# Masked levels of a gated recurrence: 128 stationary keys against the 64 upper queries of two chunks

## The chip, the cores and the metric

One core of one Trainium2 chip runs the whole kernel. The metric is the device time of one execution in microseconds (us). TensorE is called PE in the profile (PEld are its weight loads), VectorE DVE, ScalarE ACT, GpSimd POOL, SyncE SP.

## What is computed

The kernel is one layer of a decoder for 512 tokens of width 1024: a combined input projection, three groups of token mixers (dilated attention, a gated recurrence, block-sparse attention), an output projection, a gated MLP with a short convolution, a gated embedding and norms, all in float32. The change lies in the gated recurrence, with 4 heads, a key dimension of 128, a value dimension of 64 and chunks of 64 tokens. Cut to what matters:

```python
f = lb + (1 - lb) * sigmoid(z); log_f = log(max(f, 1e-30)); k = (1 - lb) * (1 - sigmoid(z))
b = cumsum(log_f, within the chunk)
attn[i, j] = sum_k q[i, k] * k[j, k] * exp(b[i, k] - b[j, k])   for j <= i, else 0
o = attn @ v + (q * exp(b)) @ S          # S: the state that earlier chunks leave behind
```

## The kernel before, in words

The kernel doesn't carry the state S from chunk to chunk. It forms the whole causal matrix `attn` of 512x512 for each head in levels. On the level of size s, the queries in the upper half of a block of 2s tokens meet the keys in the lower half of the same block. Keys and queries carry the decay up to the boundary between the halves, so a plain product of keys and queries gives the entries of that level. Level 0 is the diagonal; levels 1 to 6 have s = 1, 2, 4, 8, 16, 32 and stay within a chunk of 64 tokens ("masked levels"); level 7 (`HALF_LEVEL`) joins the two chunks of a block of 128, level 8 two blocks, level 9 two pairs of blocks. After each level DVE multiplies the queries and keys by one more factor of decay (`decayed`, L1460 and L1471).

Two heads form a pair. A round is one level of one pair (n = 2 x level + pair), and there are 20 of them. `b_kin` holds the keys and `b_q` the queries, with the key dimension on the 128 partitions and the 2 x 512 tokens of the pair along the free axis. In a masked round (`b_round`, L565) PE takes each of the 16 chunks of 64 tokens by itself: 64 keys are stationary and all 64 queries move. The product of the even chunk goes to partitions 0 to 63 of a score bank, that of the odd chunk to partitions 64 to 127, in the same 64 columns, so the 128x512 bank holds 2 x 8 squares of 64x64. `keep_scores` (L1488) writes them into `b_chunk` (128 x 8 x 64 for each pair): on level 0 multiplied by the mask of the diagonal, on levels 1 to 6 with `copy_predicated`, which overwrites where the level's mask is set. The mask is set where the key lies in the lower and the query in the upper half of a block of 2s:

```python
masks.append((j // (2 * s) == i // (2 * s)) & (j % (2 * s) < s) & (i % (2 * s) >= s))
```

The matmuls of L565 have float32 operands; each of them is two weight loads and two matmuls in the trace. The projections (`products`, L524 to L526) go in three passes of a higher and a lower part, each one matmul of 128x128 stationary and 128x512 moving elements.

The order is written out by hand on each engine. PE runs the 30 units of the input projection (u), eight steps k of three matmuls each, and puts the mixers' work between the steps: in units 8 to 16 two or three rounds stand behind steps k = 1, 4 and 6. Ahead of a round PE waits for the decay multiplication (`qk_ready`) and for the bank to be read (`b_kept`; two score banks alternate). DVE does in a unit, for each round n, first `decayed(n + 1)` and then `keep_scores(n)`; besides that it takes the projection's bank (L1359), and subtracts the weights' higher part (L1303, for the unit two ahead). After the masked levels ACT spreads `b_chunk` into the blocks of `b_att`, from which `b_values` (L599) forms the output. The attention's steps come behind the rounds: a score step (L633, L635) multiplies 128 stationary queries by 128 to 512 moving keys in two single passes.

Of the kernel before, what the change touches and what calls it, by code (L numbers as in the profile page):

```python
# [247 lines left out]
def build(nc, a, out):  # L248
    bias_dram = nc.dram_tensor("bias_table", [HEADS, TABLE], F32, kind="Internal").ap()
    with ExitStack() as ctx:  # L250
# [265 lines left out]
        def _(pe):  # L516
# [31 lines left out]
            def b_round(n):  # L548

                level, pair = n // 2, n % 2  # L550
                if n < 2:
                    pe.wait_ge(bq_ready, 2 * (n + 1))
                    pe.wait_ge(kin_ready, 2 * (n + 1))
                else:
                    pe.wait_ge(qk_ready, n - 1)
                fills = fills_of(n)
                keys, queries = b_kin[:, pair, :], b_q[:, pair, :]
                if fills[-1] >= 2:
                    pe.wait_ge(b_kept, kept_after(fills[-1] - 2))
                bank = score[fills[0] % 2]  # L560
                if level <= MASKED_LEVELS:
                    for c in range(2 * TT):
                        for half in range(2):
                            at = (2 * c + half) * HEAD
                            mm = pe.matmul(bank[half * HEAD:(half + 1) * HEAD, c * HEAD:(c + 1) * HEAD],  # L565
                                           keys[:, at:at + HEAD], queries[:, at:at + HEAD], start=True, stop=True)
                elif level == HALF_LEVEL:
                    for b in range(TT):
                        for hh in range(2):
                            at = hh * SEQ + b * P  # L570
                            mm = pe.matmul(bank[hh * HEAD:(hh + 1) * HEAD, b * HEAD:(b + 1) * HEAD],
                                           keys[:, at:at + HEAD], queries[:, at + HEAD:at + P], start=True, stop=True)
                elif level == HALF_LEVEL + 1:
                    for c in range(TT):
                        at = 2 * c * P
                        mm = pe.matmul(bank[:, c * P:(c + 1) * P], keys[:, at:at + P], queries[:, at + P:at + 2 * P],
                                       start=True, stop=True)
                else:
                    for hh, fill in enumerate(fills):
                        at = hh * SEQ  # L580
                        for jb in range(2):
                            mm = pe.matmul(score[fill % 2][:, 2 * jb * P:2 * (jb + 1) * P],
                                           keys[:, at + jb * P:at + (jb + 1) * P], queries[:, at + 2 * P:at + 4 * P],
                                           start=True, stop=True)
                        if hh == 0:
                            mm.then_inc(b_scored, 1)
                mm.then_inc(b_scored, 1)
# [708 lines left out]
        def _(dve):  # L1296
# [177 lines left out]
            def keep_scores(n):  # L1474
                level, pair = n // 2, n % 2
                for hh, fill in enumerate(fills_of(n)):
                    bank = score[fill % 2]
                    dve.wait_ge(b_scored, fill + 1)
                    if level <= MASKED_LEVELS:
                        if fill >= 2:  # L1480
                            dve.wait_ge(b_kept, kept_after(fill - 2))
                        else:
                            dve.wait_ge(masks_in, 16)
                            dve.wait_ge(table_out, 16)
                        mask = masks[:, level * HEAD:(level + 1) * HEAD].rearrange("p (o i) -> p o i", o=1)\
                            .to_broadcast([P, 2 * TT, HEAD])
                        to, new = b_chunk[:, pair, :, :], bank[:, :].rearrange("p (b i) -> p b i", b=2 * TT)
                        ins = dve.tensor_tensor(to, new, mask, ALU.mult) if level == 0 else dve.copy_predicated(to, mask, new)  # L1488
                    elif level == HALF_LEVEL:
                        for h in range(2):  # L1490
                            ins = dve.tensor_copy(
                                b_att[0:HEAD, 2 * pair + h, 0:TT * P].rearrange("p (b i) -> p b i", b=TT)[:, :, HEAD:P],
                                bank[h * HEAD:(h + 1) * HEAD, 0:TT * HEAD].rearrange("p (b i) -> p b i", b=TT))
                            if h == 0:
                                ins.then_inc(b_kept, 1)
                    elif level == HALF_LEVEL + 1:
                        ins = dve.tensor_copy(b_att[:, 2 * pair:2 * pair + 2, 4 * P:6 * P],
                                              bank[:, :].rearrange("p (h i) -> p h i", h=2))
                    else:
                        ins = dve.tensor_copy(b_att[:, 2 * pair + hh, 6 * P:10 * P], bank[:, :])  # L1500
                    ins.then_inc(b_kept, 1)
# [368 lines left out]
```

## Time and profile before

| | us |
|---|---|
| median of 3 runs | 738.46 (738.03 to 738.59) |
| the profiled execution | 738.44 |
| its span, first to last instruction | 736.7 |
| PE busy (matmuls) | 722.6 (98%) |
| PEld busy (weight loads) | 591.1 (80%) |
| DVE busy | 448.5 (61%) |
| ACT busy | 313.1 (43%) |
| POOL busy | 112.7 (15%) |

Busy time is counted from records. A matmul's record lasts longer than the step from one matmul to the next, since matmuls are pipelined, and the busy share of PE is therefore no measure of how well it is used. The step between the starts of two matmuls tells what one costs. A row of the timeline folds neighbouring equal instructions together (x32), and its duration then runs from the start of the first to the end of the last.

### The profile page before, as it was taken

To read this page: it belongs to the slowest core of one execution; us is meant where nothing else is said; L and a number is where in the kernel's file an instruction comes from. 1 tells how busy PE (TensorE), PEld (TensorE's weight loads), DVE (VectorE), ACT (ScalarE), POOL (GpSimd) and SP (SyncE) were. 2 spreads that over 40 slices of the span, in tenths; PEclk is the share of its full clock that TensorE was granted. 3 is DMA by queue.
4 is the path that set the end of the run, shared out by engine and by line. 5 is a ranking of instruction groups with operands and counts; after the bars stand their busy time and mean duration, and the time that the engine had idled before them with its cause. 6 is when DMAs were issued, how large, how long until landed. Compare 5 with 4: busy or idle time off the path is not lost.

```text
span 736.7 us, 10538 instructions
## 1 busy us (share of the span) xinstructions
PE 722.6 (98%) x3939; PEld 591.1 (80%) x3939; DVE 448.5 (61%) x729; ACT 313.1 (43%) x512; POOL 112.7 (15%) x92
## 2 busy tenths in 40 slices
PE   8999999999999999999999999999999999999995
PEld 6777778878888878788888888888888888888884
DVE  4676678487756735576767677676673333334546
ACT  5782214256665634454333343343432132225734
POOL 1012000026665422201011101101100000000000
PEclk9999999999999999999999999999999999999998
DMA  8423222412322102333332332323315323233202
GB/s 267 141 69 88 79 58 58 116 57 86 87 87 87 59 29 87 113 111 90 91 110 85 106 93 87 113 85 100 100 50 173 113 86 108 86 100 111 91 0 115
DMA packets 117425, 69.44 MB, mean 94 GB/s; under 512 B 2818, under 2 KB 112466, under 8 KB 117386
## 3 DMA queue, kind: packets, MB, share of 16 engines
q1 hardware_dynamic: 115518, 65.65, 30.1%
q10 hardware_dynamic: 1868, 3.26, 1.4%
q8 instruction: 26, 0.43, 0.2%
q14 instruction: 13, 0.11, 0.0%
HBM read 66.77 MB, written 2.13 MB: 94 GB/s over the span
## 4 chain that ended last, share of the span: by engine, by line
PE 91%; DVE 4%; ACT 3%; issue 1%; POOL 0%; DVEq 0%; ACTq 0%
PE bank L524 25%; PE bank L526 24%; PE bank L525 24%; PE bank L853 2%; PE bank L851 2%; PE bank L852 2%; PE bank L565 2%; PE bank L665 2%; PE bank L647 2%; DVE w_lo L1303 2%; PE bank L633 1%; PE bank L635 1%; ACT w_hi L923 1%; DVE x_t L1394 1%; PE bank L599 1%
## 5 line engine op out<-in xcount | busy, mean ns | idle before, releaser
L524 PE MATMUL bank<-h_hi,w_hi 128*128 128x512 f32 x584 | 233.1, 399 | 1.7 <-DVE b_kq L1359 0.9
L526 PE MATMUL bank<-h_hi,w_lo 128*128 128x512 f32 x584 | 227.9, 390 | 0.0
L525 PE MATMUL bank<-h_lo,w_hi 128*128 128x512 f32 x584 | 227.7, 390 | 0.0
L923 ACT ACTIVATE w_hi<-raw 128x1024 fp32r<-128x1024 f32 (+1 forms) x104 | 108.0, 1039 | 269.3 <-PE bank L526 261.2
L1303 DVE TENSOR_TENSOR w_lo<-raw,w_hi 128x1024 fp32r<-128x1024 f32 (+1 forms) x104 | 126.8, 1220 | 106.9 <-ACT w_hi L923 106.7
L524 PEld LDWEIGHTS bank<-h_hi,w_hi 128*128 128x128 f32 x584 | 109.7, 188 | 26.6 <-issue 4.7
L526 PEld LDWEIGHTS bank<-h_hi,w_lo 128*128 128x128 f32 x584 | 109.6, 188 | 23.5
L525 PEld LDWEIGHTS bank<-h_lo,w_hi 128*128 128x128 f32 x584 | 109.8, 188 | 20.8 <-issue 0.5
L1836 POOL TENSOR_SCALAR probs<-probs,row_inv 128x512 f32<-128x512 f32 (+3 forms) x48 | 65.0, 1360 | 139.4 <-DVE row_inv L1553 139.0
L524 PE MATMUL bank<-act_hi,w_hi 128*128 128x512 f32 x176 | 68.6, 389 | 0.0
L526 PE MATMUL bank<-act_hi,w_lo 128*128 128x512 f32 x176 | 68.5, 389 | 0.0
L525 PE MATMUL bank<-act_lo,w_hi 128*128 128x512 f32 x176 | 68.5, 389 | 0.0
L1359 DVE TENSOR_TENSOR scratch<-bank,r_row 128x512 f32<-128x512 f32 x54 | 37.2, 689 | 44.8 <-PE bank L526 43.7
L1844 POOL TENSOR_TENSOR conv_v<-conv_g,conv_v 128x512 f32<-128x512 f32 x22 | 28.3, 1288 | 213.1 <-DVE conv_v L1428 213.1
L1058 ACT ACTIVATE probs<-probs,row_min 128x512 f32<-128x512 f32 (+3 forms) x48 | 27.0, 563 | 35.6 <-DVE row_min L1547 35.3
L1547 DVE CUSTOM_DVE_ANT_0 probs<-bank,bias 128x512 f32<-128x512 f32 (+3 forms) x48 | 23.3, 487 | 27.4 <-PE bank L635 15.9
L526 PEld LDWEIGHTS bank<-act_hi,w_lo 128*128 128x128 f32 x176 | 33.0, 188 | 6.9
L525 PEld LDWEIGHTS bank<-act_lo,w_hi 128*128 128x128 f32 x176 | 33.0, 188 | 6.8
L524 PEld LDWEIGHTS bank<-act_hi,w_hi 128*128 128x128 f32 x176 | 33.0, 188 | 6.8
L928 ACT ACTIVATE h_hi<-x_t,vec_cols 128x512 fp32r<-128x512 f32 x16 | 11.6, 724 | 51.5 <-DVE x_t L1394 51.5
L1066 ACT ACTIVATE probs_t<-bank 128x512 f32<-128x512 f32 (+3 forms) x48 | 20.6, 430 | 9.6 <-PE bank L647 8.9
L647 PE MATMUL bank<-square,probs 128*128 128x128 f32 x120 | 20.9, 272 | 0.0
(233 smaller groups left out, 941.5 us busy)
## 6 DMA issues: line engine op xcount, KB each, us to landing
raw<-in_w_up SPq DMA_DIRECT2D x44, 512.0 KB, 3.7
raw<-in_w_in SPq DMA_DIRECT2D x26, 512.0 KB, 3.8
raw<-in_w_down SPq DMA_DIRECT2D x16, 512.0 KB, 3.4
raw<-in_w_out SPq DMA_DIRECT2D x8, 512.0 KB, 3.3
raw<-in_w_pg SPq DMA_DIRECT2D x8, 512.0 KB, 3.9
bias<-bias_table ACTq DMA_DIRECT2D x6, 512.0 KB, 3.7
raw<-in_w_down SPq DMA_DIRECT2D x8, 384.0 KB, 3.2
x_rows<-in_x SPq DMA_DIRECT2D x4, 512.0 KB, 5.1
```

The lines of the kernel that those rows point to most:

```text
L524: pe.matmul(bank, hi, x_hi, start=first, stop=False)
L525: pe.matmul(bank, hi, x_lo, start=False, stop=False)
L526: return pe.matmul(bank, lo, x_hi, start=False, stop=last)
L647: mm = pe.transpose(turned[n % 2][:, b * P:(b + 1) * P], probs[:, n % PROBS, b * P:(b + 1) * P], flip)
L923: act.activation(w_hi[:, u % SPLIT, 0:nk * ncol], raw[:, u % RAW, 0:nk * ncol], ACT.Copy)\
L1058: act.activation(probs[:, n % PROBS, 0:keys], probs[:, n % PROBS, 0:keys], ACT.Exp, scale=-1.0, bias=row_min[:, n:n + 1], accum_out=row_su ...
L1066: act.activation(probs_t[:, n % TURNED, 0:keys], turned[n % 2][:, 0:keys], ACT.Copy).then_inc(probs_t_ready, 1)
L1303: dve.tensor_tensor(w_lo[:, u % SPLIT, 0:nk * ncol], raw[:, u % RAW, 0:nk * ncol], w_hi[:, u % SPLIT, 0:nk * ncol].bitcast(F32), ALU.subtr ...
L1359: return dve.tensor_tensor(out, bank, r_row[:, :], ALU.mult)
L1547: dve.tensor_tensor_reduce(out=probs[:, n % PROBS, 0:keys], in0=score[n % 2][:, 0:keys], in1=bias[:, pair % 2, head % 2, SEQ - keys:SEQ], ...
L1836: pool.tensor_scalar(probs[:, n % PROBS, 0:keys], probs[:, n % PROBS, 0:keys], row_inv[:, n:n + 1], None, ALU.mult)\
L1844: pool.tensor_tensor(conv_v[:, j % 3, :], conv_g[:, j % 3, :], conv_v[:, j % 3, :], ALU.mult).then_inc(prod_ready, 1)
```

## The change

On levels 1 to 6 a round no longer has 16 matmuls of 64 stationary keys by 64 queries but 8 matmuls of 128 stationary keys (two neighbouring chunks) by 64 queries: of the 128 queries of the two chunks only those in the upper halves of their blocks of 2s, which the masked level needs. They are read with a stride: s elements, then s left out. The products fill all 128 partitions of the same 64 columns of the bank; the first 32 of these columns belong to the even chunk's queries, the other 32 to the odd chunk's. Of each column, the half of the partitions that holds the other chunk's keys is not used. `keep_scores` so needs two `copy_predicated`, each of 64 partitions and 8 x 32 elements, which pick from the bank the columns of their chunk and write the upper queries' places of `b_chunk`. Level 0 stays as it was.

```diff
@@ -558,7 +558,12 @@
                 if fills[-1] >= 2:
                     pe.wait_ge(b_kept, kept_after(fills[-1] - 2))
                 bank = score[fills[0] % 2]
-                if level <= MASKED_LEVELS:
+                if 1 <= level <= MASKED_LEVELS:
+                    s = 1 << (level - 1)
+                    for c in range(2 * TT):
+                        upper = b_q[:, pair, c * P:(c + 1) * P].rearrange("p (b u s) -> p b u s", u=2, s=s)[:, :, 1, :]
+                        mm = pe.matmul(bank[:, c * HEAD:(c + 1) * HEAD], keys[:, c * P:(c + 1) * P], upper, start=True, stop=True)
+                elif level == 0:
                     for c in range(2 * TT):
                         for half in range(2):
                             at = (2 * c + half) * HEAD
@@ -1482,10 +1487,20 @@
                         else:
                             dve.wait_ge(masks_in, 16)
                             dve.wait_ge(table_out, 16)
-                        mask = masks[:, level * HEAD:(level + 1) * HEAD].rearrange("p (o i) -> p o i", o=1)\
-                            .to_broadcast([P, 2 * TT, HEAD])
-                        to, new = b_chunk[:, pair, :, :], bank[:, :].rearrange("p (b i) -> p b i", b=2 * TT)
-                        ins = dve.tensor_tensor(to, new, mask, ALU.mult) if level == 0 else dve.copy_predicated(to, mask, new)
+                        if level == 0:
+                            mask = masks[:, 0:HEAD].rearrange("p (o i) -> p o i", o=1).to_broadcast([P, 2 * TT, HEAD])
+                            ins = dve.tensor_tensor(b_chunk[:, pair, :, :], bank[:, :].rearrange("p (b i) -> p b i", b=2 * TT),
+                                                    mask, ALU.mult)
+                        else:
+                            s = 1 << (level - 1)
+                            for half in range(2):
+                                rows = slice(half * HEAD, (half + 1) * HEAD)
+                                mask = masks[rows, level * HEAD:(level + 1) * HEAD]\
+                                    .rearrange("p (o b u s) -> p o b u s", o=1, u=2, s=s)[:, :, :, 1, :]\
+                                    .to_broadcast([HEAD, 2 * TT, HEAD // (2 * s), s])
+                                to = b_chunk[rows, pair, :, :].rearrange("p c (b u s) -> p c b u s", u=2, s=s)[:, :, :, 1, :]
+                                new = bank[rows, :].rearrange("p (c h b s) -> p c h b s", c=2 * TT, h=2, s=s)[:, :, half, :, :]
+                                ins = dve.copy_predicated(to, mask, new)
                     elif level == HALF_LEVEL:
                         for h in range(2):
                             ins = dve.tensor_copy(
```

PE, unit 9 of the input projection, from the last projection matmuls ahead of a round of level 1 to those behind it (`b_kq` are keys and queries). Before:

```order
L524 MATMUL bank<-h_hi,w_hi 128x512
L525 MATMUL bank<-h_lo,w_hi 128x512
L526 MATMUL bank<-h_hi,w_lo 128x512
L565 MATMUL bank<-b_kq 64x64 x16
L524 MATMUL bank<-h_hi,w_hi 128x512
L525 MATMUL bank<-h_lo,w_hi 128x512
L526 MATMUL bank<-h_hi,w_lo 128x512
```

Now:

```order
L524 MATMUL bank<-h_hi,w_hi 128x512
L525 MATMUL bank<-h_lo,w_hi 128x512
L526 MATMUL bank<-h_hi,w_lo 128x512
L565 MATMUL bank<-b_kq 128x64 x8
L524 MATMUL bank<-h_hi,w_hi 128x512
L525 MATMUL bank<-h_lo,w_hi 128x512
L526 MATMUL bank<-h_hi,w_lo 128x512
```

Eight matmuls with 128 stationary columns stand where sixteen with 64 stood; nothing has changed its place (in the trace each of them is two rows).

DVE, units 8 and 9, the rounds of levels 1 and 2 (`b_chunk` are the kept scores; `b_kq` the decay multiplications; `b_gate` and `w_lo` belong to the projection). Before:

```order
L1488 COPY_PREDICATED b_chunk<-masks,bank 128x512
L1359 TENSOR_TENSOR b_gate<-bank,r_row 128x512
L1303 TENSOR_TENSOR w_lo<-raw,w_hi 128x1024
L1471 TENSOR_TENSOR b_kq<-b_kq,b_f 128x2x512
L1488 COPY_PREDICATED b_chunk<-masks,bank 128x512
L1471 TENSOR_TENSOR b_kq<-b_kq,b_f 128x2x512
L1488 COPY_PREDICATED b_chunk<-masks,bank 128x512
```

Now:

```order
L1503 COPY_PREDICATED b_chunk<-masks,bank 64x256 x2
L1364 TENSOR_TENSOR b_gate<-bank,r_row 128x512
L1308 TENSOR_TENSOR w_lo<-raw,w_hi 128x1024
L1476 TENSOR_TENSOR b_kq<-b_kq,b_f 128x2x512
L1503 COPY_PREDICATED b_chunk<-masks,bank 64x256 x2
L1476 TENSOR_TENSOR b_kq<-b_kq,b_f 128x2x512
L1503 COPY_PREDICATED b_chunk<-masks,bank 64x128x2 x2
```

Each masked write has become two of half the partitions and half the elements; the decay multiplication behind it stands where it stood. Lines behind the edit have moved by 5 (L1303 is now L1308), and the masked write from L1488 to L1503.

## Rows read from the trace of the kernel before

**Rows 1.** The page, parts 1 and 2: busy us, and the granted clock in 40 slices.

```profile
PE 722.6 (98%) x3939; PEld 591.1 (80%) x3939; DVE 448.5 (61%) x729; ACT 313.1 (43%) x512; POOL 112.7 (15%) x92
...
PEclk9999999999999999999999999999999999999998
```

**Rows 2.** The page, part 4: the chain that ended last, by engine and by line.

```profile
PE 91%; DVE 4%; ACT 3%; issue 1%; POOL 0%; DVEq 0%; ACTq 0%
PE bank L524 25%; PE bank L526 24%; PE bank L525 24%; PE bank L853 2%; PE bank L851 2%; PE bank L852 2%; PE bank L565 2%; PE bank L665 2%; PE bank L647 2%; DVE w_lo L1303 2%; PE bank L633 1%; PE bank L635 1%; ACT w_hi L923 1%; DVE x_t L1394
```

**Rows 3.** The waits of PE from 55 us on: total, times, longest.

```profile
PE bank L633 <- DVE row_min L1547: 1.0, 1, 1.0
PE bank L524 <- DVE b_kq L1359: 0.9, 1, 0.9
PE bank L539 <- POOL sumsq L1814: 0.4, 1, 0.4
PE bank L524 <- DVE x_t L1394: 0.2, 1, 0.2
```

**Rows 4.** The timeline of PE: start us, duration us, line, operation.

```profile
73.61 0.40 PE L526 MATMUL bank<-h_hi,w_lo 128*128 128x512 f32 x1
73.94 1.15 PE L565 MATMUL bank<-b_kq 128*64 128x64 f32 x32
75.02 0.50 PE L524 MATMUL bank<-h_hi,w_hi 128*128 128x512 f32 x1
75.36 0.40 PE L525 MATMUL bank<-h_lo,w_hi 128*128 128x512 f32 x1
...
108.40 1.15 PE L565 MATMUL bank<-b_kq 128*64 128x64 f32 x32
...
109.82 0.39 PE L525 MATMUL bank<-h_lo,w_hi 128*128 128x512 f32 x1
```

**Rows 5.** The timeline of PEld (weight loads) in the same round.

```profile
73.94 1.01 PEld L565 LDWEIGHTS bank<-b_kq 128*64 128x64 f32 x32 [0.36 <-issue]
```

**Rows 6.** The timeline of PE about a round of the half level (L571).

```profile
112.79 0.39 PE L526 MATMUL bank<-h_hi,w_lo 128*128 128x512 f32 x1
113.11 0.69 PE L571 MATMUL bank<-b_kq 128*64 128x64 f32 x16
...
114.06 0.39 PE L525 MATMUL bank<-h_lo,w_hi 128*128 128x512 f32 x1
```

**Rows 7.** The timeline of PE about a round of level 8 (L576).

```profile
119.91 0.39 PE L526 MATMUL bank<-h_hi,w_lo 128*128 128x512 f32 x1
120.14 1.05 PE L576 MATMUL bank<-b_kq 128*128 128x128 f32 x8
...
121.26 0.40 PE L525 MATMUL bank<-h_lo,w_hi 128*128 128x512 f32 x1
```

**Rows 8.** Groups by shape, 127 to 130 us: a round of the last level (L582).

```profile
L582 PE MATMUL bank<-b_kq 128*128 128x256 f32 x8 | 1.9, 378 | 0.0
```

**Rows 9.** The timeline of PEld, then PE, about a score step of the attention.

```profile
169.98 0.19 PEld L635 LDWEIGHTS bank<-k_lo,q_both 128*128 128x128 f32 x1
170.09 0.19 PEld L524 LDWEIGHTS bank<-h_hi,w_hi 128*128 128x128 f32 x1
170.20 0.19 PEld L525 LDWEIGHTS bank<-h_lo,w_hi 128*128 128x128 f32 x1
...
170.04 0.28 PE L635 MATMUL bank<-k_lo,q_both 128*128 128x128 f32 x1
```

**Rows 10.** DVE by shape, 60 to 112 us, and its timeline at the half level.

```profile
L1488 DVE COPY_PREDICATED b_chunk<-masks,bank 128x512 f32<-128x512 int32 x12 | 8.9, 738 | 5.3 <-PE bank L565 5.3
...
117.32 0.87 DVE L1491 COPY b_att<-bank 64x256 f32<-64x256 f32 x2
```

**Rows 11.** Busy us (instructions) of PE, PEld, DVE, ACT, POOL, 60 to 110; then DVE's timeline.

```profile
60.00:110.00 50.00, 50.00 (x593) 39.36 (x592) 35.84 (x40) 9.27 (x11) 0.95 (x1) 1.00 0.24 67
...
106.09 1.22 DVE L1471 TENSOR_TENSOR b_kq<-b_kq,b_tot 128x1024 f32<-128x1024 f32 x1
```

## The prediction

> **What bounds the kernel now.** I began with the busy table and the slices. TensorE is busy for 722.6 us of a span of 736.7 us, and its clock is granted at nine tenths or more in every slice but the last [rows 1]; so the full 2.4 GHz level holds in the stretch that the change touches. The chain that ended last lies on PE for 91%, and the line of the masked rounds (L565) is in it by name with 2% [rows 2]. The reader is to see two things there: TensorE is the bound, and the edited matmuls are on the path and not beside it.
>
> Busy time says little about a pipelined engine, so I next asked what PE waits for. After 55 us it waited four times for another engine, together 2.5 us, and never ahead of or within a changed round [rows 3]. The engine is fed without a gap, so what a round costs is read from how far it pushes the next projection matmul back. An unedited projection matmul starts 0.23 us after the one before it. In the round at 73.94 us the last of them before the round starts at 73.61, and the second one behind it at 75.36 [rows 4]. I take the second because the first one's record starts early and is longer than usual (0.50 us), which hides a part of the cost. From 73.61 to 75.36 is 1.75 us; two ordinary steps of 0.23 are 0.46; the round costs **1.29 us**. All fourteen rounds of L565 look alike in the timeline: from its first matmul to the second projection matmul behind it this round takes 1.42 us, and the last one, at 108.40, takes 1.42 as well [rows 4]. Twelve of them are changed (six levels, two pairs): 15.5 us of PE time are at stake.
>
> **What those 1.29 us consist of.** A float32 matmul of the program is two instructions in the trace, so the 16 matmuls of a round are 32 rows, each with a weight load of its own. Their weight loads span 1.01 us for 32, one lasting 0.138 us, hence (1.01 - 0.138)/31 = 0.028 us from one to the next [rows 5]; the matmuls give (1.15 - 0.222)/31 = 0.030 [rows 4]. The half level next door has 16 such instructions of the same shape, and by the same reading costs 114.06 - 112.79 - 0.46 = 0.81 us [rows 6]. The two together separate a slope and a constant: (1.29 - 0.81)/16 = 0.030 us an instruction, and 1.29 - 32 x 0.030 = 0.33 us fixed for a round that uses the array in two halves of 64 columns.
>
> The whole-array rounds are the model for the new form. Level 8 has 8 instructions of 128 stationary and 128 moving columns: 121.26 - 119.91 - 0.46 = 0.89 us, which is 8 x 0.111 with nothing fixed left over [rows 7]. So the change **removes** the fixed 0.33 us of each round and 16 of its 32 instructions; what matters is the price of the 16 that stay.
>
> **The price of one new instruction.** It loads 128 columns and streams 64. Streaming: a round of the last level has 8 instructions of 256 moving columns in 1.9 us, one lasting 0.378, hence (1.9 - 0.378)/7 = 0.217 us each [rows 8]; that is 0.85 ns a column, and 64 columns are 0.054 us. That is the lower bound, which holds if the weight load hides behind other work. The upper one is 0.111 us, if the load sets the pace. Level 8 can't tell these apart, because 128 moving columns also stream in 128 x 0.85 = 0.108 us. The score step of the attention can. There, two matmuls of 128 columns go through in a single pass: 512 columns of that kind take 0.23 us, so 128 take 0.06. Yet the weight loads start at 169.98, 170.09 and 170.20: 0.11 us apart, although the matmul between them has only 0.06 us of streaming [rows 9]. A load of 128 columns waits for the one before it. The same shape of load (128*128, 128x128, 0.19 us) is what the new form issues, so I take **0.111 us**.
>
> The Trainium skill offers another figure: "TensorE: Matmul & The Clock Gate", section Back-to-back issue gap, gives about 81 ns for each pair of weight load and matmul at 128 columns in a sustained stream. By it a round would cost 16 x 0.081 = 1.30 us and the change nothing. The same page, section LDWEIGHTS (loading the stationary operand), has a load take its columns over 1.2, so 107 ns for 128, and by that the sum would be 12 x (16 x 0.107 - 1.29) = +5.1 us. The load starts of this trace are 110 ns apart, on the side of the second rule; no row shows 81.
>
> **The sum.** New round: 16 x 0.111 = 1.78 us. Old round: 1.29 us. Difference +0.49 us, twelve times: **+5.9 us**. The bounds: with 0.054 us an instruction the round is 0.86 us, -0.43 us, in all -5.1 us; with 0.108 it is 1.73 and the sum +5.3.
>
> **The stride.** The moving operand now takes every second run of 1 to 32 elements. No row before has a matmul with a strided moving operand. The lower end is no cost. For the other end I take twice the streaming, 0.108 us instead of 0.054: that is still no more than the load's 0.111, so it costs nothing either. It must be slower than half speed to show; that is a rival below. I take nothing, since the load leaves 0.057 us of room in each instruction.
>
> **VectorE.** A masked write of 128x512 takes 0.738 us [rows 10]. It becomes two of 64x256 elements. The nearest row with such a pair is the half level's two copies of 64x256 out of the bank: 0.87 us for both [rows 10]. So +0.13 us a round, +1.6 us of DVE in all; the bounds are 0, and 0.74 more if a strided element costs double. DVE is busy 35.84 of the 50 us from 60 to 110 and has waited 5.3 us for L565 before these very writes [rows 10, 11]. What is queued behind them is the next decay multiplication (L1471), for which PE waits. The tightest place that I found is at 106.09: it ends at 107.31, and the round that needs it begins at 108.40 [rows 4, 11], 1.1 us to spare, and the round ahead of it now lasts 0.49 us longer. So 0.13 us is covered there and costs nothing; were that cover gone, it would be up to 1.6 us. The mask wait, the waits on the two score banks and the number of increments stay the same, and no DMA moves; SP, ScalarE and GpSimd keep their instructions. Their work falls due later by PE's delay and gains slack.
>
> **Does the shift reach the end?** Everything behind the rounds follows PE: three of the four waits after 55 us stand behind work that PE itself feeds, and the fourth (0.9 us) lies ahead of the first round [rows 3]. I see no later wait for something that runs on its own clock, so all 5.9 us arrive. The profiled execution took 738.44 us (span 736.7 us and 1.7 us around it), 0.02 below the median of the runs shown, 738.46. So 738.44 + 5.9 = **744.3 us**.
>
> **Rivals.** (1) *The loads hide* (faster). Weight loads run ahead and only streaming counts: 0.054 us an instruction, and the fixed 0.33 us goes. For it: in the projections loads of 0.19 us vanish behind matmuls of 0.23 us. Against it: in [rows 9] there is less streaming than load and the load's pace shows. It decides as soon as the step between instructions is under 1.29/16 = 0.081 us. Full effect -5.1 us: 733.3 us. Chance 0.05. (2) *Half hidden* (no change). The step lies midway between the bounds, 0.082 us: 1.31 us a round, +0.02, in all +0.3 us: 738.7 us. For it only that the two bounds lie this far apart; against it [rows 9]. Chance 0.05. The skill's 81 ns would be this case. (3) *The stride stalls the array* (slower than forecast). A moving operand read at a quarter of its speed takes 4 x 0.054 = 0.216 us in each instruction; were it so in all levels, the round would be 3.46 us, +2.17, in all +26 us: 764.5 us; in the two rounds of level 1 alone, where single elements are read, 2 x 16 x (0.216 - 0.111) = +3.4 us: 747.7 us. No row speaks for it, none excludes it. Chance 0.05. (4) *VectorE becomes late*: with 0.74 us more a round in twelve rounds against the waits it has, some 2 to 3 us would reach PE, 747 us. Against it: the cover counted above, to which the slower rounds add. Chance 0.04. That the edit does not do what it says is excluded by the order of instructions: each round has 8 matmuls of 128x64 for 16 of 64x64.
>
> **How the numbers follow.** The forecast has 0.81, rival 1 0.05, rival 2 0.05, rivals 3 and 4 together 0.09. A measurement of this kernel tells about 0.2% (1.5 us) from no change. Its own range is +5.1 to +5.9 us for the step between 0.107 and 0.111, and about 1 us on either side for records rounded to 0.01 us and for waits further on. The 8-in-10 range need reach no farther than that and a little to rivals 3 and 4: 742.0 to 747.0 us. Faster 0.05, same 0.05, slower 0.90.
>
> **What would show it right or wrong.** Right: L565 has 12 groups of 16 rows 128*128 128x64 whose weight loads start 0.11 us apart; from the last projection matmul before a round to the second behind it 2.24 us instead of 1.75; PE's waits after 55 us unchanged; the writes of b_chunk in pairs, about 0.87 us together, and DVE still waiting for L565 before most of them. Wrong: steps near 0.055 or 0.08 us (rivals 1 and 2), a step that grows at the low levels (rival 3), or a PE wait for b_kq or b_chunk ahead of a round (rival 4). A gap of full size in the rounds with an unchanged total would mean that a later stage was not bound by PE after all.

## The result and the profile after

The changed kernel takes 744.4 us (median of 4 runs, 744.07 to 744.63) against 738.36 us (4 runs, 738.03 to 738.59) for the kernel before: a ratio of 1.0082, 95% interval 1.007 to 1.0094. It is **slower by 6.0 us**. The forecast was 744.3 us.

The page of the changed kernel: span, busy us of each engine, and the granted clock in 40 slices.

```profile
span 742.6 us, 10166 instructions
...
PE 728.4 (98%) x3747; PEld 601.0 (81%) x3747; DVE 453.3 (61%) x741; ACT 313.2 (42%) x512; POOL 112.6 (15%) x92
...
PEclk9999999999999999999999999999999999999998
```

The span grew by 742.6 - 736.7 = 5.9 us and PE's busy time by 728.4 - 722.6 = 5.8, with 192 matmul records fewer (3747 for 3939). The clock is where it was. Fewer matmuls and more time: what a matmul costs has changed, and not how many there are. The chain that ended last, by engine and by line, shows where:

```profile
PE 91%; DVE 4%; ACT 3%; issue 1%; POOL 0%; DVEq 0%; ACTq 0%
PE bank L524 24%; PE bank L525 24%; PE bank L526 23%; PE bank L565 3%; PE bank L856 2%; PE bank L858 2%; PE bank L857 2%; PE bank L670 2%; PE bank L652 2%; DVE w_lo L1308 2%; PE bank L638 1%; PE bank L640 1%; ACT w_hi L928 1%; DVE x_t L1399
```

The shares are the old ones [rows 2], but L565 is there with 3% instead of 2%. PE's waits from 55 us on (total, times, longest) are the same four with the same sizes as in [rows 3]; the lines have only moved by 5 behind the edit:

```profile
PE bank L638 <- DVE row_min L1562: 1.0, 1, 1.0
PE bank L524 <- DVE b_kq L1364: 0.9, 1, 0.9
PE bank L539 <- POOL sumsq L1829: 0.4, 1, 0.4
PE bank L524 <- DVE x_t L1399: 0.2, 1, 0.2
```

So nothing downstream took the delay up, and nothing added to it. The timeline of PE about one round (start, duration, line, operation), to be read as [rows 4]:

```profile
70.65 0.40 PE L526 MATMUL bank<-h_hi,w_lo 128*128 128x512 f32 x1
70.88 1.89 PE L565 MATMUL bank<-b_kq 128*128 128x64 f32 x16
72.59 0.47 PE L524 MATMUL bank<-h_hi,w_hi 128*128 128x512 f32 x1
72.90 0.39 PE L525 MATMUL bank<-h_lo,w_hi 128*128 128x512 f32 x1
```

From the last projection matmul before the round to the second one behind it is 72.90 - 70.65 = 2.25 us; two ordinary steps of 0.23 off, the round costs 1.79 us instead of 1.29. The 16 matmuls step by (1.89 - 0.275)/15 = 0.108 us on average (0.275 is the median record of one). The average hides two sizes: the first step is 0.058 us, since the first load was done ahead of the round, and the fourteen others are 0.110 to 0.113 us. This round is level 1, where single elements are read. The last of the twelve, level 6 with runs of 32, is the same to 0.01 us:

```profile
113.55 0.40 PE L526 MATMUL bank<-h_hi,w_lo 128*128 128x512 f32 x1
113.78 1.89 PE L565 MATMUL bank<-b_kq 128*128 128x64 f32 x16
...
115.80 0.39 PE L525 MATMUL bank<-h_lo,w_hi 128*128 128x512 f32 x1
```

The weight loads (PEld) of the first of these rounds run through without a gap into those of the projection; the load behind the sixteen starts at 72.56, and the one behind that 0.11 us later:

```profile
70.65 1.99 PEld L565 LDWEIGHTS bank<-b_kq 128*128 128x128 f32 x16
72.56 0.19 PEld L524 LDWEIGHTS bank<-h_hi,w_hi 128*128 128x128 f32 x1
72.67 0.19 PEld L525 LDWEIGHTS bank<-h_lo,w_hi 128*128 128x128 f32 x1
```

(72.56 - 70.88)/15 = 0.112 us from one load to the next: the first goes ahead beneath the projection's matmul, the fifteen others and the one behind them follow each other (the second load starts with the first matmul, at 70.88). Twelve rounds at +0.50 us are 6.0 us, the whole difference.

On VectorE the pair of masked writes is in two sizes. First the timeline: two rounds of levels 1 and 2, one of level 3, one of level 6. Then the group of all 24 (busy us, mean ns, and the idle time ahead with what ended it):

```profile
73.34 1.47 DVE L1503 COPY_PREDICATED b_chunk<-masks,bank 64x256 f32<-64x256 int32 x2
...
82.25 1.47 DVE L1503 COPY_PREDICATED b_chunk<-masks,bank 64x256 f32<-64x256 int32 x2
...
85.78 0.87 DVE L1503 COPY_PREDICATED b_chunk<-masks,bank 64x256 f32<-64x256 int32 x2 [0.81 <-PE bank L565]
...
112.52 0.89 DVE L1503 COPY_PREDICATED b_chunk<-masks,bank 64x256 f32<-64x256 int32 x2
```

```profile
L1503 DVE COPY_PREDICATED b_chunk<-masks,bank 64x256 f32<-64x256 int32 x24 | 12.8, 533 | 8.8 <-PE bank L565 8.7
```

The pairs take 0.87 to 0.91 us from level 3 on, as the copies of [rows 10] do, but 1.47 to 1.49 on levels 1 and 2. DVE still waited 8.7 us for L565 ahead of them.

### The profile page after: what moved, and what is told of

It reads as the page before. It is cut to its first block, busy times and chain, and to the rows that moved or that the text cites. A ratio compares the mean times of both kernels' runs of the same rounds, so it can differ in the third digit from the quotient of the medians.

```text
span 742.6 us, 10166 instructions
## 1 busy us (share of the span) xinstructions
PE 728.4 (98%) x3747; PEld 601.0 (81%) x3747; DVE 453.3 (61%) x741; ACT 313.2 (42%) x512; POOL 112.6 (15%) x92
## 4 chain that ended last, share of the span: by engine, by line
PE 91%; DVE 4%; ACT 3%; issue 1%; POOL 0%; DVEq 0%; ACTq 0%
PE bank L524 24%; PE bank L525 24%; PE bank L526 23%; PE bank L565 3%; PE bank L856 2%; PE bank L858 2%; PE bank L857 2%; PE bank L670 2%; PE bank L652 2%; DVE w_lo L1308 2%; PE bank L638 1%; PE bank L640 1%; ACT w_hi L928 1%; DVE x_t L1399 1%; PE bank L604 1%
## 5 line engine op out<-in xcount | busy, mean ns | idle before, releaser
L1308 DVE TENSOR_TENSOR w_lo<-raw,w_hi 128x1024 fp32r<-128x1024 f32 (+1 forms) x104 | 126.8, 1220 | 106.1 <-ACT w_hi L928 106.0
L565 PEld LDWEIGHTS bank<-b_kq 128*128 128x128 f32 x192 | 23.3, 191 | 1.0
```

Source lines behind the costliest of these rows:

```text
L565: mm = pe.matmul(bank[:, c * HEAD:(c + 1) * HEAD], keys[:, c * P:(c + 1) * P], upper, start=True, stop=True)
L1308: dve.tensor_tensor(w_lo[:, u % SPLIT, 0:nk * ncol], raw[:, u % RAW, 0:nk * ncol], w_hi[:, u % SPLIT, 0:nk * ncol].bitcast(F32), ALU.subtr ...
```

## Experiments

Two theories of where the 6.0 us come from stood at the start. Mine: the weight load of 128 columns sets the pace of a new matmul, and the old form was cheap because two halves of the array worked side by side, at the price of a fixed 0.33 us. The rivals: streaming with its stride is the cost, or VectorE's longer writes are.

### pe_only: the matmuls alone

```diff
-                            for half in range(2):
-                                rows = slice(half * HEAD, (half + 1) * HEAD)
...
-                                new = bank[rows, :].rearrange("p (c h b s) -> p c h b s", c=2 * TT, h=2, s=s)[:, :, half, :, :]
-                                ins = dve.copy_predicated(to, mask, new)
+                        mask = masks[:, level * HEAD:(level + 1) * HEAD].rearrange("p (o i) -> p o i", o=1)\
+                            .to_broadcast([P, 2 * TT, HEAD])
+                        to, new = b_chunk[:, pair, :, :], bank[:, :].rearrange("p (b i) -> p b i", b=2 * TT)
+                        ins = dve.tensor_tensor(to, new, mask, ALU.mult) if level == 0 else dve.copy_predicated(to, mask, new)
```

> Only the matmuls of the change; the masked write stays one copy_predicated of 128x512, so the wrong columns of the bank are kept on levels 1 to 6. My theory (the +6.0 us lie in the weight loads of PE, the split write on VectorE is covered): the same as the full change, 744.4 us within 0.5, PE step 0.108 to 0.111 us, DVE busy some 5 us less. Rival (VectorE's longer writes cost part of the time): 1 to 5 us less than the full change.

744.54 us (4 runs; ratio to before 1.0085, 1.0069 to 1.01). The whole cost is there without the split writes. The group of masked writes, still of 128x512, waits for L565 longer than any before:

```profile
L1493 DVE COPY_PREDICATED b_chunk<-masks,bank 128x512 f32<-128x512 int32 x12 | 8.9, 742 | 12.2 <-PE bank L565 12.2
```

12.2 us of idle time ahead of twelve writes, against 8.7 with the writes split. The split writes are busy for 12.8 - 8.9 = 3.9 us more; that came out of VectorE's waiting (3.5 us less of it), and none of it reached PE. The rival on VectorE is out.

### half_queries: half the queries, but 64 keys

```diff
                     for c in range(2 * TT):
-                        upper = b_q[:, pair, c * P:(c + 1) * P].rearrange("p (b u s) -> p b u s", u=2, s=s)[:, :, 1, :]
-                        mm = pe.matmul(bank[:, c * HEAD:(c + 1) * HEAD], keys[:, c * P:(c + 1) * P], upper, start=True, stop=True)
+                        for half in range(2):
+                            at = (2 * c + half) * HEAD
+                            upper = b_q[:, pair, at:at + HEAD].rearrange("p (b u s) -> p b u s", u=2, s=s)[:, :, 1, :]
+                            mm = pe.matmul(bank[half * HEAD:(half + 1) * HEAD, c * HEAD:c * HEAD + HEAD // 2],
+                                           keys[:, at:at + HEAD], upper, start=True, stop=True)
```

> One part of the change alone: only the upper queries move, read with the stride, but the stationary operand stays 64 keys of one chunk in one half of the array (16 matmuls of 64 stationary and 32 moving columns a round), and the masked write is one of 128 partitions x 256 elements. Everything is computed. My theory (the weight loads set the pace, here 64 columns in each of two halves): the round costs 1.29 us as before, 738.4 us within 0.5. Rival (streaming sets the pace): 32 columns stream in half of 0.054 us, so in two halves a step of 0.014 instead of 0.030 us, -0.5 us a round, 732.4 us. If the stride costs something, it is over 738.9.

737.86 us (10 runs, 737.53 to 738.26; ratio 0.9994, 0.9984 to 1.0003): no difference that can be told. The timeline of PE about a round:

```profile
67.02 0.40 PE L526 MATMUL bank<-h_hi,w_lo 128*128 128x512 f32 x1
67.34 1.12 PE L567 MATMUL bank<-b_kq 128*64 128x32 f32 x32
...
68.73 0.40 PE L525 MATMUL bank<-h_lo,w_hi 128*128 128x512 f32 x1
```

The weight loads (PEld) of the same round:

```profile
67.34 1.01 PEld L567 LDWEIGHTS bank<-b_kq 128*64 128x64 f32 x32 [0.37 <-issue]
```

(1.12 - 0.223)/31 = 0.029 us a step with 32 moving columns, against 0.030 with 64 [rows 4] (a record lasts 0.223 us here), and the loads span 1.01 us for 32 in both [rows 5]. So in the old form too it isn't streaming that sets the step. The round costs 68.73 - 67.02 - 0.46 = 1.25 us. Half the streaming is worth at most 0.04 us in a round. The stride, read here too, costs nothing.

### move32 and move128: less and more streaming behind a load of 128

```diff
-                        upper = b_q[:, pair, c * P:(c + 1) * P].rearrange("p (b u s) -> p b u s", u=2, s=s)[:, :, 1, :]
-                        mm = pe.matmul(bank[:, c * HEAD:(c + 1) * HEAD], keys[:, c * P:(c + 1) * P], upper, start=True, stop=True)
+                        upper = b_q[:, pair, c * P:c * P + HEAD].rearrange("p (b u s) -> p b u s", u=2, s=s)[:, :, 1, :]
+                        mm = pe.matmul(bank[:, c * HEAD:c * HEAD + HEAD // 2], keys[:, c * P:(c + 1) * P], upper, start=True, stop=True)
```

> The changed kernel with 32 instead of 64 moving columns in each matmul of levels 1 to 6: the upper queries of the odd chunk are left out, and VectorE keeps what lies in the bank. My theory (the load of 128 columns sets the pace): the step stays 0.108 to 0.111 us, the round 1.79 us, 744.4 us. Rival (streaming or a fixed cost with it sets it): step 0.08 or less, 741 us or less.

```diff
+                        mm = pe.matmul(bank[:, c % TT * P:(c % TT + 1) * P], keys[:, c * P:(c + 1) * P],
+                                       b_q[:, pair, c * P:(c + 1) * P], start=True, stop=True)
```

> The changed kernel with all 128 neighbouring queries of the two chunks moving instead of the 64 upper ones (the bank holds the products of four of the eight pairs of chunks, so the scores kept on levels 1 to 6 are not the reference's). My theory (the load of 128 columns sets the pace, and 128 columns stream in no more than 0.108 us): step 0.108 to 0.111 us, 744.4 us, so that the halving of the queries bought nothing. Rival (the step is a sum of a fixed part and streaming): 0.13 to 0.16 us, 748 us or more.

744.31 us with 32 columns and 744.5 with 128 (one run each), against 744.4 with 64. The timelines of PE, move32 first:

```profile
66.77 0.39 PE L526 MATMUL bank<-h_hi,w_lo 128*128 128x512 f32 x1
67.00 1.86 PE L565 MATMUL bank<-b_kq 128*128 128x32 f32 x16
68.70 0.48 PE L524 MATMUL bank<-h_hi,w_hi 128*128 128x512 f32 x1
```

```profile
66.97 0.39 PE L526 MATMUL bank<-h_hi,w_lo 128*128 128x512 f32 x1
67.20 1.95 PE L564 MATMUL bank<-b_kq 128*128 128x128 f32 x16
68.90 0.48 PE L524 MATMUL bank<-h_hi,w_hi 128*128 128x512 f32 x1
```

From the projection matmul ahead of the round to the first one behind it is 1.93 us in both, as with 64 columns (72.59 - 70.65 = 1.94). A fourfold change of the moving operand moves nothing. **The load sets the pace**, and the change's halving of the queries bought nothing: the 64 columns stream in a gap in which 128 would have fitted.

What a load costs isn't settled by its columns alone. In the kernel before, four loads of 128 columns but only 44 rows (the turning of the convolution's weights, L753) stand in the timeline of PEld:

```profile
38.33 0.32 PEld L753 LDWEIGHTS bank<-square,conv_rows 44*128 44x128 f32 x4 [0.35 <-issue]
```

One lasts 0.139 us, so they start (0.32 - 0.139)/3 = 0.060 us apart, about half of the 0.112 with 128 rows. The 0.112 us hold for loads of 128 rows and 128 columns. No run varies the rows.

### contig64 and stream256: the stride

```diff
+                        mm = pe.matmul(bank[:, c * HEAD:(c + 1) * HEAD], keys[:, c * P:(c + 1) * P],
+                                       b_q[:, pair, c * P + HEAD:(c + 1) * P], start=True, stop=True)
```

> The changed kernel with 64 neighbouring queries of the second chunk as the moving operand in place of the strided ones (the scores of levels 1 to 6 so belong to other queries). My theory (the stride is hidden under the load or costs nothing): the step stays 0.108 to 0.111 us at all levels, 744.4 us. Rival (the stride is part of the cost): less than 744 us.

```diff
+                        some = b_q[:, pair, SEQ:2 * SEQ].rearrange("p (b u s) -> p b u s", u=2, s=s)[:, :, 1, :]
+                        if pair:
+                            some = b_q[:, pair, SEQ:SEQ + 256]
+                        mm = pe.matmul(bank[:, c % 2 * 256:(c % 2 + 1) * 256], keys[:, c * P:(c + 1) * P], some, start=True, stop=True)
```

> A measurement of the stride where streaming and not the load sets the pace: on levels 1 to 6 each of the 8 matmuls moves 256 columns, with pair 0 read with the stride of its level (every second run of 1 to 32 elements), with pair 1 neighbouring ones; the scores of these levels are not the reference's. My theory (a stride of up to 32 elements costs TensorE nothing): step 0.217 us in both, at each level. Rival (short runs are read slower): pair 0 slower than pair 1 at levels 1 and 2, up to double.

contig64 took 744.67 us and stream256 764.25 (one run each). In contig64's form the stride is free. Its records are those of the changed kernel:

```profile
L564 PE MATMUL bank<-b_kq x192: 217/275/275, 67.3 to 115.7; 128*128 128x64 f32 x192
```

In stream256, where streaming sets the pace, the stride isn't quite free. The rounds of level 1 pair 0 (strided), level 1 pair 1 (neighbouring), level 2 pair 0 (strided) and level 2 pair 1 in the timeline of PE:

```profile
66.64 3.79 PE L567 MATMUL bank<-b_kq 128*128 128x256 f32 x16
...
72.34 3.61 PE L567 MATMUL bank<-b_kq 128*128 128x256 f32 x16
...
77.85 3.79 PE L567 MATMUL bank<-b_kq 128*128 128x256 f32 x16
...
84.90 3.61 PE L567 MATMUL bank<-b_kq 128*128 128x256 f32 x16
```

3.79 against 3.61 us for 16 matmuls, one of them lasting 0.38: (3.79 - 0.38)/15 = 0.227 us with runs of 1 and 2 elements, (3.61 - 0.38)/15 = 0.215 with neighbouring ones, 6% more. From level 3 on (runs of 4 and more) the strided rounds are 3.61 to 3.62 like the others. I expected no cost at all; the rival was right that short runs are slower, but far from double. On 64 columns it would be 0.003 us, hidden under the load.

### one_half: are the two halves worth anything?

```diff
+                            to = half if level == 0 else 0
-                            mm = pe.matmul(bank[half * HEAD:(half + 1) * HEAD, c * HEAD:(c + 1) * HEAD],
+                            mm = pe.matmul(bank[to * HEAD:(to + 1) * HEAD, c * HEAD:(c + 1) * HEAD],
```

> The kernel before with all 16 products of a round of levels 1 to 6 in the lower half of the array and of the partitions, none in the upper (the even chunks' scores are overwritten, the upper partitions of the bank keep older values). My theory (the step of 0.030 us before comes from two halves that load and stream side by side): the step doubles to 0.054 to 0.056 us, the round goes from 1.29 to some 2.1 us, +0.8 us twelve times, 748 us. Rival (the two halves take turns, and 0.030 is what a 64x64 matmul costs): 738.4 us.

749.57 us (one run; the kernel before took 737.85 beside it). A round in the timeline of PE:

```profile
66.91 0.40 PE L526 MATMUL bank<-h_hi,w_lo 128*128 128x512 f32 x1
67.24 2.08 PE L566 MATMUL bank<-b_kq 128*64 128x64 f32 x32
...
69.58 0.40 PE L525 MATMUL bank<-h_lo,w_hi 128*128 128x512 f32 x1
```

Its weight loads (PEld):

```profile
67.24 1.94 PEld L566 LDWEIGHTS bank<-b_kq 128*64 128x64 f32 x32 [0.37 <-issue]
```

(2.08 - 0.222)/31 = 0.060 us a step, twice the 0.030 of the kernel before, and the round costs 69.58 - 66.91 - 0.46 = 2.21 us. So the old form had its speed from two halves side by side, and the rival (they take turns) is out. The loads tell it more exactly, because their first step isn't longer than the others (that of the matmuls is 0.107): (1.94 - 0.138)/31 = 0.058 us from one load to the next, against (1.01 - 0.138)/31 = 0.028 with two halves [rows 5].

The step is above the 0.054 that I took from streaming because it isn't streaming: half_queries showed that half the columns leave the old form's step as it was. A load of 64 columns has a pace of 0.058 us, one of 128 columns 0.112, nearly the double, with the same 64 columns moving. An old and a new round load the same number of columns, 32 x 64 = 16 x 128; the old one loads 64 of them into each half at the same time. That is what the change gave away.

### paired and paired2: the fixed 0.33 us

```diff
 def rounds_in(slot):
-    return [n for n in range(ROUNDS) if ROUND_SLOT + n * ROUND_SLOTS // ROUNDS == slot]
+    return [n for n in range(ROUNDS) if ROUND_SLOT + max(n // 2 - 1, 0) == slot]
+
+def places_in(slot):
+    return (1, 1, 6, 6) if slot == ROUND_SLOT else (5, 5) if slot < ROUND_SLOT + HALF_LEVEL else (1, 5)
...
-                for at, n in zip((1, 4, 6), rounds_in(slot)):
+                for at, n in zip(places_in(slot), rounds_in(slot)):
```

> The kernel before with the two rounds of a level put behind each other on TensorE, levels 0 to 7 (unit 8 has levels 0 and 1 behind steps 1 and 6, each later unit one level behind step 5). Nothing of the work changes. My theory (a visit to the half-array form costs a fixed 0.33 us, whatever its length): eight visits less, -2.6 us, 735.8 us, if VectorE's decay multiplications come in time; a wait for them shows as a PE wait of L565's successor and would eat up to 1 us in unit 8. Rival (the 0.33 us are part of the matmuls' own cost, as a warm-up of the first loads of each bank): 738.4 us.

736.72 us (11 runs, 736.23 to 736.82) against 738.41 for the kernel before, ratio 0.9978 (0.9969 to 0.9987). A visit of two rounds in the timeline of PE, and its loads in that of PEld:

```profile
66.57 0.39 PE L530 MATMUL bank<-h_hi,w_lo 128*128 128x512 f32 x1
66.89 2.08 PE L569 MATMUL bank<-b_kq 128*64 128x64 f32 x64
...
69.24 0.39 PE L529 MATMUL bank<-h_lo,w_hi 128*128 128x512 f32 x1
...
66.89 1.95 PEld L569 LDWEIGHTS bank<-b_kq 128*64 128x64 f32 x64 [0.35 <-issue]
```

69.24 - 66.57 - 0.46 = 2.21 us for two rounds, which apart cost 2 x 1.29 = 2.58: 0.37 saved. Seven such visits and one of the half level (0.30) make 2.9 us; 1.7 arrived. Most of the rest is a wait that the kernel before doesn't have [rows 3]: the turning of a value unit (L623) now stands 1.0 us for VectorE to take the projection's bank. In VectorE's timeline the half level's second decay multiplication and write (from 114.84 to 116.95 us) and four operations for the attention stand ahead of that taking, which starts at 119.33. The remaining 0.2 us no row shows.

```profile
PE bank L623 <- DVE sumsq L1363: 1.0, 1, 1.0
```

paired2 takes that wait away and merges the two visits of `b_values` as well:

```diff
-    return (1, 1, 6, 6) if slot == ROUND_SLOT else (5, 5) if slot < ROUND_SLOT + HALF_LEVEL else (1, 5)
+    return (1, 1, 6, 6) if slot == ROUND_SLOT else (4, 4) if slot < ROUND_SLOT + HALF_LEVEL else (1, 5)
...
 def values_place(slot):
-    return 2
+    return 3 if slot < B_OUT_SLOT else 2
...
                     if k == 1:
                         b_values(0)
-                    if k == 4:
                         b_values(1)
```

> The pairing once more, with the wait that it brought taken away: the two rounds of a level behind step 4 instead of 5, the turning of a value unit behind step 3 instead of 2, and the two visits of b_values put together. Theory (0.37 us saved in each of 8 merged visits as in the first pairing, 0.33 in the merged b_values, and the new PE wait of 1.0 us for the value bank gone): 738.4 - 3.0 - 0.3 = 735.1 us. Rival (PE then waits elsewhere, for a decay or for the output's norm): 736.0 to 736.7 us.

**735.32 us** (5 runs, 734.85 to 735.48) against 738.43, ratio 0.9959 (0.9946 to 0.9973). The wait is gone, and the merged `b_values` (80 matmul records) is in the timeline of PE:

```profile
133.54 0.39 PE L530 MATMUL bank<-h_hi,w_lo 128*128 128x512 f32 x1
133.86 4.59 PE L603 MATMUL bank<-b_att,b_v 128*64 128x128 f32 x80
...
138.72 0.40 PE L529 MATMUL bank<-h_lo,w_hi 128*128 128x512 f32 x1
```

138.72 - 133.54 - 0.46 = 4.72 us; the two visits of 40 records each in the kernel before cost 2.53 and 2.54 us by the same reading, so 0.35 is saved. The sum is 7 x 0.37 + 0.30 + 0.35 = 3.2 us, measured 3.1. So the fixed cost belongs to the visit of the half-array form and not to the matmuls in it.

A part of it can be seen in the weight loads. Ahead of every visit they stand idle once, for 0.35 to 0.37 us, whether 32 loads follow (one_half, half_queries, [rows 5]) or 64 (paired). In the changed kernel there is no such gap: its first load starts at 70.65 us together with the last projection matmul. So the first load of a visit doesn't run beneath the matmul ahead of it. Behind a visit the first projection matmul lasts 0.50 us instead of 0.40 [rows 4]. That the array must finish one form before it loads in the other would explain both; no run separates this.

> The last kernel with the strided upper queries in the half-array form and the masked write of 128x256: PE's step stays 0.030 us, VectorE is relieved by 0.3 us a round on the levels from 3 on. Theory (the writes are covered): 0 to 0.5 us less than the last, 734.6 to 735.1 us. Rival (after the pairing VectorE is late for PE): 1 us less or more.

This is paired2 with the matmuls and the single masked write of half_queries: 735.2 us (5 runs, 734.62 to 735.36), ratio 0.9957 (0.9943 to 0.9971). It cannot be told from paired2. Both beat the kernel before and the changed one.

### dve_probe: why two levels write more slowly

```diff
+                            s, packed = {2: (1, "m"), 3: (1, "t"), 4: (2, "m"), 5: (2, "t"), 6: (1, ""), 7: (1, "mt"),
+                                         8: (1, "c"), 9: (1, "ct"), 10: (4, ""), 11: (4, "mt")}.get(n, (32, ""))
...
+                                if "m" in packed:
+                                    mask = masks[rows, 0:4 * HEAD].rearrange("p (c b s) -> p c b s", c=2 * TT, s=s)
...
+                                ins = dve.tensor_copy(to, new) if "c" in packed else dve.copy_predicated(to, mask, new)
```

> Why the pair of masked writes takes 1.48 us on levels 1 and 2 and 0.88 from level 3 on: the changed kernel with other access patterns in the writes (the scores kept are not the reference's). Rounds by number: 2 and 4 have the mask read packed and the target written with runs of 1 and 2; 3 and 5 the mask in runs and the target packed; 6 both in runs of 1; 7 both packed; 8 a plain copy out of the bank with the target in runs of 1, 9 the same packed; 10 both in runs of 4, 11 packed. Theory: it is the write in short runs, so 1.48 us in 2, 4, 6 and 8 and 0.88 in 3, 5, 7 (0.87 in 9). Rival: it is the reading of the mask, 1.48 in 3, 5, 6, 0.88 in 2, 4, 8. On the whole time no effect: 744.4 us.

744.6 us (one run), no effect on the whole, as expected. The timeline of DVE, rounds 2, 3, 4, 5 and 8:

```profile
69.15 1.50 DVE L1509 COPY_PREDICATED b_chunk<-masks,bank 64x256 f32<-64x256 int32 x2 [1.49 <-PE bank L565]
...
73.56 0.90 DVE L1509 COPY_PREDICATED b_chunk<-masks,bank 64x256 f32<-64x256 int32 x2
...
76.88 1.48 DVE L1509 COPY_PREDICATED b_chunk<-masks,bank 64x256 f32<-64x256 int32 x2 [1.16 <-PE bank L565]
...
82.45 0.90 DVE L1509 COPY_PREDICATED b_chunk<-masks,bank 64x256 f32<-64x256 int32 x2
...
95.52 0.86 DVE L1509 COPY b_chunk<-bank 64x256 f32<-64x256 f32 x2 [1.82 <-PE bank L565]
```

With the target in runs of 1 or 2 a pair takes 1.48 to 1.50 us although the mask is packed (rounds 2 and 4); with the target packed and the mask in runs 0.90 (rounds 3 and 5). So far the theory holds, and round 6 (both in runs of 1, 1.48 us) and rounds 7, 10 and 11 (0.87 to 0.91 us) fit it. But the plain copy with the target in runs of single elements takes 0.86 (round 8; the packed one 0.85). Writing in short runs alone isn't slow; a `copy_predicated` whose target has short runs is. That it reads its target as well would explain it; this is not shown.

## Why the prediction was right, point by point

- **What bounds the kernel.** PE without gaps; borne out, since all +0.50 us x 12 came through to the end and the four waits kept their sizes.
- **The old round.** 1.29 us as 32 x 0.030 + 0.33. The slope is that of two halves at once (one_half: twice as much with one), and the constant belongs to the visit. The split was a little off: from 32 to 64 instructions a visit grows by 2.21 - 1.29 = 0.92 us, so 0.029 each and 0.37 fixed. The two errors cancel in the sum, which goes by the measured 1.29 and needs neither.
- **The new instruction.** Taken as 0.111 us from the load starts at the score step [rows 9]; measured 0.112 between loads and, behind a short first step, between matmuls (0.108 on average). The new round is 1.79 us, forecast 1.78. move32 and move128 show the reason to be the right one: streaming of a quarter to the whole of the load's time changes nothing. The 81 ns of the Trainium skill ("TensorE: Matmul & The Clock Gate", Back-to-back issue gap) did not show up in any form tried here; its rule for the load (section LDWEIGHTS, 107 ns for 128 columns) lies some 5% under the 0.112 us measured. The lower end of the prediction's own range, +5.1 us for a step of 0.107, rested on that rule alone; no row shows such a step.
- **The sum.** +5.9 us forecast, +6.0 measured.
- **The stride.** Taken as nothing, and nothing it was in this form. That short runs cost 6% where streaming sets the pace is new, and far below the rival's fourfold.
- **VectorE.** This term was mis-sized: +0.13 us a round was right from level 3 on, but the four rounds of levels 1 and 2 took +0.74. It stayed within the bound that the prediction gave (0.74 more on top of 0.87) and within the cover, so the time didn't feel it: pe_only, without the split, takes the same time.
- **Rivals.** "The loads hide" and "half hidden" fell with move32 and move128, "the stride stalls the array" with contig64, "VectorE becomes late" with pe_only. Something like the last came true in another kernel: in paired, PE waited 1.0 us for VectorE, though for the projection's bank and not for the scores.

## What to carry to other kernels

Where the stationary operand changes with every matmul and the moving one is short, price the weight loads and not the multiplied elements. Here both forms load the same number of columns in a round. In the old one two loads of 64 columns go into two halves of the array side by side (0.058 us for the pair), in the new one a load of 128 columns takes 0.112. Joining the halves is a loss even though half the instructions go and half the work in them is saved; the fixed third of a microsecond that it saves in each round is less than the 0.86 us that the loads then take longer (1.79 - 32 x 0.029). These prices are for float32 loads of 128 rows; the one row with 44 rows is cheaper, so read the step between loads in your own trace. A visit to the half-array form has a price of its own (0.30 to 0.37 us), so put such blocks behind one another; and when you do, look at what is queued behind the longer burst on the engine that reads the banks.

## What the runs showed of the hardware that was not expected

- A matmul with 128 rows and 128 columns of stationary float32 costs the same 0.11 us with 32, 64 or 128 moving columns (744.31, 744.4 and 744.5 us in all). Four loads of 128 columns with 44 rows start 0.060 us apart.
- Moving float32 operands in runs of 1 or 2 elements with as many left out stream 6% slower (0.227 against 0.215 us for 256 columns); runs of 4 and more cost nothing.
- `copy_predicated` of 64x256 takes 0.74 us instead of 0.44 when its target has runs of 1 or 2 float32 elements; the mask's runs don't matter, and a plain copy whose target has runs of 1 isn't slowed (0.43 us each). With 128 partitions it is the same: 0.73 and 0.43 us for 128x256 (half_queries).
- In a single half of the array loads of 64 columns start 0.058 us apart, in two halves 0.028 together, and halving the moving columns from 64 to 32 leaves the loads' pace as it is.
- Ahead of each visit to the half-array form the loads stand idle for 0.35 to 0.37 us; merging two visits saves 0.30 to 0.37 us.
